# POOL's squares of a moved ahead of b, and the work around the recurrence respread, in a hybrid decoder step

## Chip, cores and metric

The kernel runs as one program on the 8 cores of a Trainium2 chip. Each core computes its own 256 tokens of the prompt, after the tokens that it needs of the others, and one sample token. The time is that of the device in microseconds, on the slowest core. Five engines run in parallel, each with its own instruction queue, worked off in program order: TensorE (PE), VectorE (DVE), ScalarE (ACT), GpSimd (POOL), and SyncE (SP), which issues the DMAs. They wait for one another by semaphores only.

## What is computed

Two layers of a decoder trunk, in fp32. Both have a 4-head cross-attention to a memory of 256 rows. The first layer has a gated linear recurrence beside it (RG-LRU, after a convolution over 4 tokens), the second a sliding-window attention with sinks. The edits lie in the first layer:

```python
hn = rmsnorm(x, norm_g[l]);  proj = hn @ w_in[l]
u, g_main, q_mem, g_mem = split(proj)
uc = causal_conv(u, conv0, conv_w, conv_b)
r = sigmoid(block_diag(uc, wa) + ba);  i = sigmoid(block_diag(uc, wx) + bx)
log_a = -8 * r * softplus(-lam);  a = exp(log_a)
b = sqrt(1 - a**2) * (i * uc)
h[t] = a[t] * h[t-1] + b[t]                    # over the whole prompt; the sample starts from h0
mem_n = rmsnorm(mem, mem_norm_g[l]);  k, v = split(mem_n @ w_mem_kv[l])
z = concat(h * silu(g_main), mem_attend(q_mem, k, v) * silu(g_mem));  x += z @ w_out[l]
```

## The kernel before

**Layout.** Channels lie on the 128 partitions, tokens along the free dimension. The model's 1024 channels are KT = 8 blocks. The recurrence needs all earlier tokens, so each core runs it over NPRE = 4 chunks of 416 tokens and a last one of 388 (the core's own tokens, their window and the sample). A tile is one channel block of one chunk; tile n is chunk n // 8, block n % 8, 40 in all (STEPS). Tokens in front of the prompt's start are zeros; `drop` sets a to zero there.

**Exact products.** Each fp32 operand is split into a high part, which ScalarE makes by a copy to fp32r, and a low part, the difference, by POOL or VectorE (`low`). A product is three passes of matmuls: high x high, high x low, low x high. One projection or one weight item is thus 8 x 3 = 24 matmuls. Weights come as items of 512 KB into 8 slots: load (SP), a gain of the norm (VectorE or ScalarE) where one is due, `w_hi` (ScalarE), `w_lo` (POOL, or VectorE for those in LOW_BY_DVE). The load of an item waits until the item 8 before it is used up.

**The recurrence stage.** Each engine runs its own loop over steps n, and the order of the work is the order written there. In step n:
- PE: `project(n)`, 24 matmuls; then `gate_products(n - 2)`, 8 small ones. At block 6 of a chunk (n = 6, 14, 22, 30) `over_partitions` follows: two matmuls with ones that sum the squares of the next chunk, for its rms.
- ACT: `gate_functions(n - 2)` (tanh, tanh, exp into a, tanh), `first_tap(n)`, in some steps the high part of the next chunk's x (`x_high`), or square roots of finished q tiles (`roots`, with a table load before and behind).
- POOL: `carry`, `drop`, `scan_input` of the tile 9 back (b: m1 times the root), `a_square(n - 2)`; then at block 1 and 2 squares of the next chunk's x, at 3 the two `square_pairs`, at 4 `tree_tops`, at 4, 5 and 6 `x_low` of two rows each.
- DVE: `u_out(n)` (projection times 1/rms), `input_gate(n - 3)` (m), `one_less_square(n - 3)` (q, needs POOL's a2), the three other taps of `conv_tap(n - 1)`, `scan(n - 10)`; at block 5 the low parts of rows 6 and 7 of the next x; reciprocals of the rms at block 7 and 0.

`project(n)` of a chunk's first block waits in the middle of its matmuls for the low parts of x, two rows by two. `gate_products(q)` wait for the taps of tile q. m1, q2 and a lie in rings of 8, 7 and 11 tiles.

**Around it.** Memory rows for layer 0 are loaded, squared by ACT (one instruction), summed by POOL (`memory_tree`), multiplied by their gain on ACT (8 instructions), and split. After the 40 steps come the query items (J_Q0, 4), the memory items (J_M0, 8: keys and values, evicted by DVE in `memory_result`), then the 12 gate items (J_G0) with the memory attention among them. For the last 8 tiles `scan_input` also folds in the sample's start: a·h0 is added to b of the last column and that a set to 0, in three small instructions behind links (a link waits for the instruction before it). END = 44; what is left of b and the scans then is done behind the loop, on POOL in one go ahead of the weights, on DVE one scan ahead of each memory eviction. SP holds the cache loads, and all weight loads behind them, until the last b.

## Time and profile before

| | |
|---|---|
| median of 3 runs | 661.57 us (660.26 to 667.04) |
| the profiled execution | 660.27 us |
| its span, slowest core | 658.5 us (cores: 655.4 to 658.5) |
| TensorE matmuls / weight loads busy | 602.3 us (91%) / 535.7 us (81%) |
| POOL / VectorE / ScalarE busy | 469.9 / 441.4 / 410.9 us |
| mean granted TensorE clock | 0.962 of full |

The stages on the slowest core: the start until 24.6 us, recurrence steps until 270, query items until 290, memory items until 329, then the gates of layer 0; its outputs start near 406, layer 1 takes the rest. A matmul's end in the profile is modelled, so a busy TensorE is not one at its peak; what counts is when groups of instructions start and what they waited for.

### The profile page before, as it was taken

The numbers are of one execution on the slowest core, as the hardware profiler recorded it, in microseconds if no ns is written. First come the engines' busy times: TensorE is split into PE (matmuls) and PEld (weight loads), VectorE is DVE, ScalarE is ACT, GpSimd is POOL, SyncE is SP. The second block draws the span as 40 slices with busy tenths as digits, with TensorE's granted clock in tenths as the row PEclk, the third lists the DMA queues.
The fourth block names the chain that finished last, engine by engine and source line by source line (L and its number), as shares of the span: only waits on it lengthen the run. The fifth ranks groups of instructions, "written<-read, shape, count | busy, mean of one in ns | idle before, by whom it ended". The sixth has DMA issues, their size and how long they took to land.

```text
span 658.5 us, 10102 instructions; the slowest of 8 cores (655.4 to 658.5 us)
## 1 busy us (share of the span) xinstructions
PE 602.3 (91%) x3804; PEld 535.7 (81%) x3804; DVE 441.4 (67%) x678; ACT 410.9 (62%) x700; POOL 469.9 (71%) x368
## 2 busy tenths in 40 slices
PE   9896999899899899793999998999899998998993
PEld 7785887787678688593999988999899997887893
DVE  6557778998998999887467675210941567999113
ACT  4485979779779799972366464342555534767520
POOL 1799578879878739999633678779499734464692
PEclk9897999899999999798899998999989988999998
DMA  8800200200200232132453242435645531222301
GB/s 232 277 1 0 106 1 0 106 1 0 99 1 0 97 97 98 62 129 96 161 196 125 92 169 92 167 129 186 196 158 185 162 125 65 97 87 75 115 14 65
DMA packets 19152, 66.96 MB, mean 102 GB/s; under 512 B 2464, under 2 KB 4384, under 8 KB 18720
## 3 DMA queue, kind: packets, MB, share of 16 engines
q1 hardware_dynamic: 19104, 66.32, 30.2%
q8 instruction: 30, 0.49, 0.3%
q14 instruction: 18, 0.15, 0.1%
HBM read 62.86 MB, written 3.46 MB: 101 GB/s over the span
## 4 chain that ended last, share of the span: by engine, by line
PE 38%; DVE 20%; POOL 16%; ACT 14%; issue 9%; DMA 2%; SPq 0%; DVEq 0%; ACTq 0%; POOLq 0%
PE bank L551 13%; PE bank L698 12%; PE bank L468 7%; POOL w_lo L1450 3%; DVE uc L1145 3%; DVE tg L1214 2%; POOL m L1531 2%; ACT P L890 2%; PE bank L520 2%; POOL x_lo L1450 2%; ACT thr L808 2%; DMA x_raw<-in_x 2%; POOL a L1513 2%; DVE h L1168 1%; DVE kvn_raw L1176 1%
## 5 line engine op out<-in xcount | busy, mean ns | idle before, releaser
L1450 POOL TENSOR_TENSOR w_lo<-w_raw,w_hi 128x1024 fp32r<-128x1024 f32 x84 | 213.4, 2556 | 75.8 <-ACT w_hi L792 72.2
L468 PE MATMUL bank<-x_hi,w_hi 128*128 128x420 f32 (+1 forms) x312 | 116.5, 373 | 3.1 <-POOL w_lo L1450 1.7
L468 PE MATMUL bank<-x_lo,w_hi 128*128 128x420 f32 (+1 forms) x312 | 110.8, 355 | 0.0
L468 PE MATMUL bank<-x_hi,w_lo 128*128 128x420 f32 (+1 forms) x312 | 110.7, 355 | 0.0
L792 ACT ACTIVATE w_hi<-w_raw 128x1024 fp32r<-128x1024 f32 x82 | 84.8, 1050 | 32.6 <-DVE w_raw L1061 23.8
L468 PEld LDWEIGHTS bank<-x_hi,w_hi 128*128 128x128 f32 x312 | 59.7, 191 | 27.8 <-issue 22.8
L1145 DVE SCALAR_TENSOR_TENSOR uc<-bank,prm,uc 128x416 f32<-128x416 f32 (+1 forms) x120 | 77.1, 642 | 2.5
L1513 POOL TENSOR_TENSOR a<-aa 128x416 f32<-128x416 f32 (+1 forms) x40 | 44.8, 1121 | 38.6 <-ACT bank L815 38.6
L808 ACT ACTIVATE thr<-bank,dvp 64x416 f32<-64x416 f32 (+1 forms) x80 | 47.9, 599 | 34.6 <-PE bank L520 33.5
L698 PE MATMUL bank<-z_hi,w_hi 128*128 128x388 f32 (+1 forms) x192 | 61.0, 318 | 2.9 <-POOL z_lo L1450 2.8
L468 PEld LDWEIGHTS bank<-x_lo,w_hi 128*128 128x128 f32 x312 | 59.9, 192 | 1.5 <-issue 0.5
L468 PEld LDWEIGHTS bank<-x_hi,w_lo 128*128 128x128 f32 x312 | 59.6, 191 | 1.1
L698 PE MATMUL bank<-z_lo,w_hi 128*128 128x388 f32 (+1 forms) x192 | 60.5, 315 | 0.0
L698 PE MATMUL bank<-z_hi,w_lo 128*128 128x388 f32 (+1 forms) x192 | 60.2, 314 | 0.0
L551 PE MATMUL bank<-x1n_hi,w_hi 128*128 128x260 f32 x192 | 56.7, 295 | 0.0
L551 PE MATMUL bank<-x1n_lo,w_hi 128*128 128x260 f32 x192 | 55.2, 288 | 0.0
L551 PE MATMUL bank<-x1n_hi,w_lo 128*128 128x260 f32 x192 | 55.1, 287 | 0.0
L520 PE MATMUL bank<-uc,bd 64*64 64x416 f32 (+1 forms) x320 | 38.6, 554 | 17.1 <-DVE uc L1145 17.1
L551 PE MATMUL bank<-mn_hi,w_hi 128*128 128x256 f32 x128 | 39.0, 305 | 10.2 <-POOL w_lo L1450 8.6
L551 PE MATMUL bank<-x_hi,w_hi 128*128 128x388 f32 x128 | 45.3, 354 | 1.4 <-DVE tg L1204 1.4
L1531 POOL TENSOR_TENSOR m<-m,q 128x416 f32<-128x416 f32 (+1 forms) x40 | 45.8, 1146 | 0.0
L1450 POOL TENSOR_TENSOR z_lo<-zf,z_hi 128x256 fp32r<-128x256 f32 (+2 forms) x24 | 22.5, 944 | 31.4 <-ACT z_hi L909 31.2
(214 smaller groups left out, 1588.5 us busy)
## 6 DMA issues: line engine op xcount, KB each, us to landing
w_raw<-in_w SPq DMA_DIRECT2D x90, 512.0 KB, 3.5
x_raw<-in_x SPq DMA_DIRECT2D x8, 840.0 KB, 8.3
mn_raw<-in_mem_T SPq DMA_DIRECT2D x2, 1024.0 KB, 5.2
x_raw<-in_x SPq DMA_DIRECT2D x2, 784.0 KB, 6.6
x_res<-in_x_res SPq DMA_DIRECT2D x1, 1552.0 KB, 8.2
ks<-in_cache_k SPq DMA_DIRECT2D x2, 512.0 KB, 5.0
vs<-in_cache_v SPq DMA_DIRECT2D x2, 512.0 KB, 5.8
out_mem_k<-mem_kT SPq DMA_DIRECT2D x2, 512.0 KB, 3.3
```

Of the source, the lines that this page charges most:

```text
L468: last = mm(U[n % 3][:, 0:w], a[i][:, k, :], b, start=(k == 0 and q == 0), stop=(k == KT - 1 and q == 2))
L520: last = mm((GR, GI)[g][q % 2][o:o + 64, 0:w], m.bd[e, i, g, :], x[e, 0:w], start=True, stop=True)
L551: last = mm(m.bank[p % 2][:, 0:n], a[s][:, k, :], b[:, k, o:o + n], start=(k == 0 and q == 0), stop=(k == KT - 1 and q == 2))
L698: last = mm(m.bank[p % 2][:, 0:w], a[s][:, b, :], z[l][:, k, :], start=(k == 0 and q == 0), stop=(k == NI - 1 and q == 2))
L792: f(m.w_hi[j % SLOTS][:, :, :], m.w_raw[j % SLOTS][:, :, :], ACT.Copy).then_inc(w_hi, 1)
L808: last = f(thr[e, 0:w], GR[q % 2][o, 0:w], ACT.Tanh, bias=m.dvp[o, i, 2:3], scale=0.5)
L890: last = f(P[0:r, b, 0:n], src, ACT.Exp, bias=m.negm[0:r, s, b:b + 1], scale=MEM_SCALE if kind in ("m", "sm") else 1.0, accum_out=m.sums[0 ...
L1145: stt(x, u[:, k + 1:k + 1 + w], prm(i, R_CW + k), x, ALU.mult, ALU.add).then_inc(*((conv, 1) if k < 3 else (uc_ready, 1)))
L1214: stt(g, m.th[0][i % 2][:, :], 1.0, g, ALU.add, ALU.mult).then_inc(g_ready, 1)
L1450: tt(dst, raw, hi.bitcast(F32), ALU.subtract).then_inc(done, 1)
L1513: tt(m.a2[q % 3][:, 0:w], a, a, ALU.mult).then_inc(a2_ready, 1)
L1531: last = tt(b, b, m.q2[:, s % RING, 0:w], ALU.mult)
```

## The change

- The two gains of input weights on POOL go to VectorE; the later input weights are shifted (U_ITEMS). The sinks' sign is turned by ScalarE at step 8. ScalarE touches Tanh once ahead of the loop.
- POOL: `a_square` ahead of `scan_input`; q then waits for b of seven tiles before. Square pairs at blocks 3 and 4, tree tops at 5. Low parts of x: rows 4-5 at block 4, 0-1 at 6, 2-3 at 7; VectorE's rows 6 and 7 at blocks 4 and 5. ScalarE makes the second half of the high parts first.
- Memory: squares and gains on POOL, high parts at steps 35 and 38.
- The first two query items stand ahead of the gate products of tiles 38 and 39; the second writes a third bank.
- The sample's start is folded in once for all tiles behind the scans (`states`). Late b are spread among the weights' low parts; late scans come behind the evictions. SP's cache loads wait for the last m1; the load of x_res also waits for the first attention result.

```diff
+U_ITEMS = {0: (3, 4), 1: (5,), 2: (6,), 3: (7,)}
+LOW_X_AT = {4: 2, 6: 0, 7: 1}
 sync_program
                 if j == J_G0 + 3:
-                    s.wait_ge(b_ready, STEPS)
+                    s.wait_ge(m1_ready, STEPS)
                 if j == J_G0 + 10:
                     s.wait_ge(scan_done, STEPS)
+                    used(s, 0)
 pe_program
                     if i == 0 and k == KT - 2:
-                        pe.wait_ge(x_lo0, c + 1)
-                    elif i == 0 and k % 2 == 0:
-                        pe.wait_ge(x_lo, 3 * c + k // 2 + 1)
+                        pe.wait_ge(x_lo0, 2 * c + 1)
+                    elif i == 0 and k < 4 and k % 2 == 0:
+                        pe.wait_ge(x_lo, 3 * c + 2 + k // 2)
...
                 if p < 2:
-                    pe.wait_ge(uc_ready, STEPS - 2 + 2 * p)
+                    pe.wait_ge(uc_ready, STEPS - 1 + p)
...
+                if n >= STEPS:
+                    item(J_Q0 + n - STEPS, P_Q0 + n - STEPS, m.x_lo[0], m.x_hi[0], NF, HIST)
                 if n >= 2:
                     gate_products(n - 2)
                 if i == 6 and c < NPRE:
                     over_partitions(ss_of_chunk(c + 1), m.sq[:, 0, 0:xwidth(c + 1)], (tree_top, c + 1))
-                if n >= STEPS:
-                    item(J_Q0 + n - STEPS, P_Q0 + n - STEPS, m.x_lo[0], m.x_hi[0], NF, HIST)
 act_program
+            f(m.spare2[:, 0:1], m.eps[:, 0:1], ACT.Tanh)
...
-                if n < 5:
-                    input_weights(n + 3)
-                if n == LAST + 2:
-                    act.wait_ge(mem_ld, 16)
-                    act.wait_ge(ss_done, ss_of_chunk(NPRE))
-                    f(m.msq[:, :, :], m.mn_raw[0][:, :, :], ACT.Square).then_inc(sq_done, 1)
+                if n == KT:
+                    act.wait_ge(sink_ld, 32)
+                    for x in (m.nsink_bc, m.nsink8):
+                        f(x[:, :], x[:, :], ACT.Copy, scale=-1.0).then_inc(sinks_turned, 1)
+                for j in U_ITEMS.get(n, ()):
+                    input_weights(j)
                 if c < NPRE:
                     if i in (3, 4):
-                        x_high(c + 1, i - 3)
+                        x_high(c + 1, 4 - i)
...
-                if n in (LAST + 4, LAST + 6):
-                    memory_gain((n - LAST - 4) // 2)
-                if n == STEPS:
-                    memory_gain(2)
-                    memory_gain(3)
-                if n >= STEPS:
-                    memory_high(n - STEPS)
+                if n in (LAST + 3, LAST + 6):
+                    memory_high((n - LAST) // 3 - 1)
 dve_program
                 v.wait_ge(a2_ready, q + 1)
+                if q >= RING:
+                    v.wait_ge(b_ready, q - RING + 1)
...
+            def states():
+                v.wait_ge(scan_done, STEPS)
+                h0, e = m.prm[:, :, R_H0], NF - 1
+                tt(m.ah0[:, 0:1], m.aa[:, RING_A - 1, e:e + 1], h0[:, 0:1], ALU.mult)
+                c_.link(tt(m.ah0[:, 1:KT], m.aa[:, 0:KT - 1, e], h0[:, 1:KT], ALU.mult))
+                c_.link(tt(m.h_fin[:, :, e], m.ah0[:, :], m.m1[:, 0:KT, e], ALU.add))
...
-                if n == 4:
-                    v.wait_ge(sink_ld, 32)
-                    nc.vector.tensor_scalar(m.nsink_bc[:, :], m.nsink_bc[:, :], -1.0, None, ALU.mult)
-                    nc.vector.tensor_scalar(m.nsink8[:, :], m.nsink8[:, :], -1.0, None, ALU.mult)
-                if n < 3:
-                    gain(n + 3)
+                for j in U_ITEMS.get(n, ()):
+                    gain(j)
...
-                if c < NPRE and i == 5:
-                    v.wait_ge(x_hi, 2 * c + 4)
-                    b, e, w = (c + 1) % 2, slice(KT - 2, KT), xwidth(c + 1)
+                if c < NPRE and i in (4, 5):
+                    v.wait_ge(x_hi, 2 * c + 3)
+                    b, e, w = (c + 1) % 2, KT - 6 + i, xwidth(c + 1)
                     low(m.x_lo[b][:, e, 0:w], m.x_raw[b][:, e, 0:w], m.x_hi[b][:, e, 0:w], x_lo0)
...
                 weights(J_M0 + 3 + t)
-                for s in late[t:t + 1]:
-                    scan(s)
                 memory_result(t)
+                if 1 <= t <= len(late):
+                    scan(late[t - 1])
 pool_program
+            def memory_squares():
+                for h in range(2):
+                    last = tt(m.msq[:, half(h), :], m.mn_raw[0][:, half(h), :], m.mn_raw[0][:, half(h), :], ALU.mult)
+                last.then_inc(sq_done, 1)
+            def memory_gain(h):
+                x = m.mn_raw[0][:, half(h), :]
+                tt(x, x, bc(m.prm[:, half(h), R_MG], M), ALU.mult).then_inc(n_raw[MEM[0]], 1)
...
-                last = tt(b, b, m.q2[:, s % RING, 0:w], ALU.mult)
-                if s >= LAST:
-                    a = m.aa[:, s % RING_A, NF - 1:NF]
-                    own.link(last)
-                    own.link(tt(m.ah0[:, :], a, m.prm[:, s % KT, R_H0:R_H0 + 1], ALU.mult))
-                    own.link(tt(b[:, NF - 1:NF], b[:, NF - 1:NF], m.ah0[:, :], ALU.add))
-                    last = nc.gpsimd.memset(a, 0.0)
-                last.then_inc(b_ready, 1)
+                tt(b, b, m.q2[:, s % RING, 0:w], ALU.mult).then_inc(b_ready, 1)
...
+                if 2 <= n < STEPS + 2:
+                    a_square(n - 2)
                 for s in b_at(n):
                     scan_input(s)
-                if 2 <= n < STEPS + 2:
-                    a_square(n - 2)
-                if n < 5:
-                    input_weights(n + 3)
-                if n in (1, 2):
-                    gain(n + 5)
...
                     if i in (1, 2):
                         squares(c + 1, i - 1)
-                    if i == 3:
-                        square_pairs(c + 1, 0)
-                        square_pairs(c + 1, 1)
-                    if i == 4:
+                    if i in (3, 4):
+                        square_pairs(c + 1, i - 3)
+                    if i == 5:
                         tree_tops(c + 1)
-                    if 4 <= i < 7:
-                        x_low(c + 1, i - 4)
+                    if i in LOW_X_AT:
+                        x_low(c + 1, LOW_X_AT[i])
...
+            late, j = b_at(END), END - (STEPS - AHEAD + 1)
+            for first, s in ((J_M0 + 5, late[0:2]), (J_M0 + 7, late[2:]), (J_G0 + AHEAD, [])):
+                for j in range(j, first):
+                    weights(j)
+                j = first
+                for q in s:
+                    scan_input(q)
```

## Rows read from the trace of the kernel before

**Rows 1.** The page: busy time of each engine, share of the span, instructions

```profile
PE 602.3 (91%) x3804; PEld 535.7 (81%) x3804; DVE 441.4 (67%) x678; ACT 410.9 (62%) x700; POOL 469.9 (71%) x368
```

**Rows 2.** Timeline (start, us, engine, line, operation [idle before]): gate products, steps 7 and 8

```profile
71.48 0.93 PE L520 MATMUL bank<-uc,bd 64*64 64x416 f32 x8
77.13 0.93 PE L520 MATMUL bank<-uc,bd 64*64 64x416 f32 x8
```

**Rows 3.** Timeline, TensorE: gate products of step 5

```profile
57.53 1.66 PE L520 MATMUL bank<-uc,bd 64*64 64x416 f32 x8 [5.14 <-DVE uc L1145]
```

**Rows 4.** Timeline, TensorE: gate products of steps 13, 15, 16; the sum in 14

```profile
105.36 0.93 PE L520 MATMUL bank<-uc,bd 64*64 64x416 f32 x8
...
111.87 0.97 PE L527 MATMUL bank<-sq,ones 128*128 128x420 f32 x2
...
119.43 1.31 PE L520 MATMUL bank<-uc,bd 64*64 64x416 f32 x8 [2.00 <-DVE uc L1145]
...
126.62 0.93 PE L520 MATMUL bank<-uc,bd 64*64 64x416 f32 x8
```

**Rows 5.** Timeline, TensorE: inside the projection of step 24, and its gate products

```profile
173.22 0.46 PE L468 MATMUL bank<-x_hi,w_hi 128*128 128x420 f32 x1 [0.77 <-POOL x_lo L1450]
...
175.71 0.93 PE L520 MATMUL bank<-uc,bd 64*64 64x416 f32 x8
```

**Rows 6.** Timeline, VectorE: q of tile 1, and the second sinks instruction

```profile
51.31 0.59 DVE L1158 SCALAR_TENSOR_TENSOR q<-a,bank 128x416 f32<-128x416 f32 x1 [3.42 <-POOL a L1513]
...
53.56 1.99 DVE L1379 TENSOR_SCALAR neg_sinks<-neg_sinks 8x2 f32<-8x2 f32 x1
```

**Rows 7.** Timeline: gate products of step 33 and POOL's a² of their tile

```profile
230.09 0.93 PE L520 MATMUL bank<-uc,bd 64*64 64x416 f32 x8 [0.57 <-DVE uc L1145]
...
234.18 0.88 POOL L1513 TENSOR_TENSOR a<-aa 128x416 f32<-128x416 f32 x1 [1.72 <-ACT bank L815]
```

**Rows 8.** Timeline, ScalarE and POOL: last gate functions of steps 12, 13; POOL's step 12

```profile
104.79 0.69 ACT L815 ACTIVATE bank<-thr,dvp 128x416 f32<-128x416 f32 x1
109.95 0.68 ACT L815 ACTIVATE bank<-thr,dvp 128x416 f32<-128x416 f32 x1
...
101.22 3.96 POOL L1486 TENSOR_TENSOR sq<-sq 128x840 f32<-128x840 f32 x2
106.14 1.08 POOL L1531 TENSOR_TENSOR m<-m,q 128x416 f32<-128x416 f32 x1
...
108.02 2.02 POOL L1491 TENSOR_TENSOR sq<-sq 128x840 f32<-128x840 f32 x1
...
111.16 2.69 POOL L1450 TENSOR_TENSOR x_lo<-x_raw,x_hi 128x840 fp32r<-128x840 f32 x1
```

**Rows 9.** Windows, TensorE (from:to, us, busy, instructions, granted clock, DMA share, GB/s)

```profile
57.00:60.00 3.00, 2.46 (x11) 0.50 0.00 0
...
120.00:124.00 4.00, 4.00 (x19) 0.59 0.96 380
```

**Rows 10.** Timeline: VectorE's scans of tiles 0 and 2, its tile 32; TensorE's step 40

```profile
91.97 1.01 DVE L1168 TENSOR_TENSOR_SCAN h<-aa,m 128x416 f32<-128x416 f32 x1
...
103.73 2.33 DVE L1168 TENSOR_TENSOR_SCAN h<-aa,m 128x416 f32<-128x416 f32 x1
...
226.42 0.57 DVE L1131 TENSOR_TENSOR bank<-bank,rstd 128x388 f32<-128x388 f32 x1
...
269.02 1.57 PE L520 MATMUL bank<-uc,bd 64*64 64x388 f32 x8 [4.66 <-DVE uc L1145]
```

**Rows 11.** Timeline: TensorE in two memory items, POOL's first late b, the weight behind

```profile
297.44 0.38 PE L551 MATMUL bank<-mn_hi,w_hi 128*128 128x256 f32 x1 [1.41 <-DVE mem_kT L1189]
...
312.50 0.55 PE L551 MATMUL bank<-mn_hi,w_hi 128*128 128x256 f32 x1 [8.62 <-POOL w_lo L1450]
...
296.21 1.67 POOL L1531 TENSOR_TENSOR m<-m,q 128x388 f32<-128x388 f32 x1
...
309.44 2.92 POOL L1450 TENSOR_TENSOR w_lo<-w_raw,w_hi 128x1024 fp32r<-128x1024 f32 x1
```

More of the change, by code:

```diff
@@ L148, in __init__ @@
         self.kw, self.vw = F("kw", [128, W]), F("vw", [128, W])
-        eps = F("eps", [128, 2])
-        self.eps, self.spare = eps[:, 0:1], eps[:, 1:2]
-        self.ah0 = F("a_h0", [128, 1])
+        eps = F("eps", [128, 3])
+        self.eps, self.spare, self.spare2 = eps[:, 0:1], eps[:, 1:2], eps[:, 2:3]
+        self.ah0 = F("a_h0", [128, KT])
         stats = F("row_stats", [128, 5, 3, 4])
@@ L283, in build @@
         sq_done, mem_tree, tree, tree_top, ss_done, rt_done, r_ready = (sem(n) for n in "sq_done mem_tree tree tree_top ss_done rt_done r_ready".split())
-        wu_g, wu_g_pool, wu_hi, wu_lo0, wu_lo, x_hi, x_lo0, x_lo = (sem(n) for n in "wu_g wu_g_pool wu_hi wu_lo0 wu_lo x_hi x_lo0 x_lo".split())
+        wu_g, wu_hi, wu_lo0, wu_lo, x_hi, x_lo0, x_lo = (sem(n) for n in "wu_g wu_hi wu_lo0 wu_lo x_hi x_lo0 x_lo".split())
         u_done, u_ev, conv0, conv, uc_ready, g_done, act_own, act_done, a2_ready, m1_ready, q2_ready, root_done, b_ready, scan_done, carried = (
@@ L309, in build, with bank_of @@
         flipped = psum[:, 4:6, :]
+        def bank_of(p):
+            return U[2] if p == P_Q0 + 1 else m.bank[p % 2]
         def full(eng, p):
@@ L550, in item @@
                     for q, (a, b) in enumerate(((m.w_hi, hi), (m.w_hi, lo), (m.w_lo, hi))):
-                        last = mm(m.bank[p % 2][:, 0:n], a[s][:, k, :], b[:, k, o:o + n], start=(k == 0 and q == 0), stop=(k == KT - 1 and q == 2))
+                        last = mm(bank_of(p)[:, 0:n], a[s][:, k, :], b[:, k, o:o + n], start=(k == 0 and q == 0), stop=(k == KT - 1 and q == 2))
                 last.then_inc(item_done, 1)
```

62 lines of the change are left out of this document (30 added, 32 removed).

## Prediction

> **What bounds the kernel now.** I read the page first: TensorE is busy for 91% of the span, and none of the other engines is near that [rows 1]. So every microsecond counts in which TensorE stands still, and I looked for those in the timeline of TensorE, from the start to 330 us, where all the edits lie. In the recurrence stage one loop step is a projection (24 matmuls) and the gate products of the tile two before it. Undisturbed, gate products follow each other by 5.65 us [rows 2], and the step with a sum over partitions takes 0.49 more (its two small matmuls). Eight steps, a chunk, would thus take 45.7 us.
>
> They take more, in five places. In front of the gate products of step 5 stands a stall of 5.14, and from these (57.53) to those of step 8 (77.13) 19.6 us pass where three steps and the sum take 17.4: 7.3 lost [rows 2, 3]. From step 8 (77.13) to 16 (126.62) it is 49.49, so 3.8 lost, with a stall of 2.00 [rows 2, 4]; from 16 to 24 (175.71) 49.09, 3.4 lost [rows 4, 5]; from there to VectorE's first instruction for tile 32 at 226.42 it is 50.7 where 45.6 would do, 5.1 lost [rows 5, 10]. From 226.42 until 269.02 VectorE sets the pace: TensorE then waits 4.66 for it [rows 10]. Last come the memory items (24 matmuls each), where TensorE stands 1.41 (an eviction queued behind a scan) and 8.62 us (POOL's low half of a weight, queued behind its last scan inputs) [rows 11].
>
> **The change part by part.**
>
> *Step 4.* The stall of 5.14 comes from VectorE: it waited 3.42 for POOL's a², then negated the sinks, from the end of q at 51.9 to 55.55, ahead of its taps [rows 6]. The sinks go to ScalarE at step 8; POOL loses its two gains of weights, which stood ahead of its a², and VectorE takes them at steps 2 and 3, where it waits for TensorE and for a². Taking them out of POOL's queue, I find a² of tile 1 about 2.5 us sooner, and VectorE's taps of tile 3 done before TensorE asks. The whole of it goes: **-7.3**.
>
> *The old losses of the chunks.* They come from VectorE being late by a step's rest (a low half of x in one piece, a scan slowed by POOL [rows 10], waits for a²). The low half is now split over two steps. More important, any longer stall of TensorE elsewhere gives VectorE time to catch up. All of 3.8 + 3.4 + 5.1 goes: **-12.3**.
>
> *The sum over partitions.* TensorE's place for it stays: right behind the gate products of steps 6, 14, 22, 30. POOL's tree tops, which it waits for, move from step 4 of the chunk to step 5, behind that step's a² and b. Before, in the second chunk, POOL had done them at 111.16 and TensorE came at 111.87: 0.7 us to spare [rows 4, 8]. Now POOL's step 13 begins with a², which needs the gate functions, which need the gate products of step 13 (105.36 on this time line, 6.51 before the sum [rows 4]). A chain of one step, free of any queue, is: gate products to a² 4.09 [rows 7], a² 0.84, b 1.04, tree tops 3.14 (108.02 to 111.16) [rows 7, 8]. That is 9.11, so TensorE waits at least 2.6. ScalarE is later than that here, because of the square-root table and the high halves: it ends this tile at 110.63, 5.27 after the gate products [rows 8], 1.2 more. And POOL has its own queue: in step 12 it can begin only at 105.48, when ScalarE's tile ends [rows 8], and then does a² 0.9, b 1.05, one pair of squares 2.0 and a low half 2.6, until 112.1; then carry, a², b and tops, until about 117.5. TensorE waits **5.6**, in the last chunk, with narrower tiles, 5.3. In the first chunk there is no b and the step comes earlier: TensorE would come at 57.53 - 5.14 + 5.65 + 0.86 = 58.9 [rows 3], and by the prices above POOL's tops end near 62.0 (two halves of squares, a weight's low half and a low half of x are ahead of them) and not before 60.5: **3.2**, at least 1.6. Together **+19.7** (least: 1.6 + 3 x 2.6 = 9.4).
>
> *The low halves of x.* Their order becomes rows 4-5 (step 4), 0-1 (step 6), 2-3 (step 7); before it was steps 4, 5, 6. The projection that opens the next chunk now waits for the last of them at its seventh matmul. In the kernel before even the step-6 place was already late: TensorE stalls 0.77 for POOL's x_lo [rows 5]. Now this low half stands one step later, in POOL's queue behind a² and b of step 7, and that a² needs the gate products that TensorE issues just before the projection. From the start of these gate products it is 4.09 to a², 0.84, 1.04, and 2.0 to 2.7 for the low half [rows 7, 8]: 8.0 to 8.7. TensorE is there after 0.9 for the gate products and six of the 24 matmuls in the other 4.8 of a step, at 2.1 [rows 2]. It waits 5.9 to 6.6, and no load or backlog makes this shorter, since the chain starts at TensorE itself. I take 6.1 three times, and 4.9 in the first chunk (no b): **+23.2**.
>
> *The clock.* Behind the stalls of 5.14 and 2.00 the granted clock was 0.50 and 0.59 (the 1.2 GHz level) [rows 9]. Its price: from 119.43 to 126.62 a step took 7.19 instead of 5.65, 1.5 us [rows 4]. Eight new stalls, all but one of 5 us or about, by 1.6: **+12.8**; least 0 (behind 0.77 at 173.22 nothing was lost).
>
> *POOL's a² ahead of b.* q may be written only when b of seven tiles before is done, and the change adds that wait, so VectorE now waits for the later of the two, and POOL does both in the same step as before. Nothing is gained for q; b waits for ScalarE where it used to run in the gap. Queued behind q on VectorE are the three taps, for which TensorE waits. In the first four chunks the new stalls cover it. In the last chunk VectorE has no gap to cover it.
>
> *The last chunk.* The memory's squares (two halves) and gains (two) are four POOL instructions of 128x1024; a POOL subtraction of that shape took 2.92 at its slowest here [rows 11]. On ScalarE the same work lay beside TensorE's path, so taking it off gives nothing. POOL has gaps for them, so the least is nothing; the most is that VectorE stands for all four, 11.7. Working through steps 33 to 37 with the prices of a² and b, I estimate b late for q twice, by 1 to 1.5 each: **+2.5**. A scan took 1.01 alone and 2.33 while POOL added pairs of squares [rows 10]. The Trainium skill (SBUF — State Buffer, "SBUF: two separate sides") says that VectorE and GpSimd share a pair of ports under an exclusive lock, so that the loser stands still for the whole instruction of the other; by this rule the work moved to POOL would cost the upper bound, and the sum would be 9 us more. The slowed scan agrees with it, but in this stretch POOL's instructions meet mostly PSUM reads of VectorE, so I stay near the low end.
>
> *Query items.* The first one now stands ahead of the gate products but waits for the same taps, so the 4.66 stays [rows 10]; the order changes, not the sum. The gate functions of the last two tiles move back by one item, into what follows, where POOL's and VectorE's queues have that much room.
>
> *The tail.* Five tiles' b, each with small a·h0 instructions behind links, held POOL from 296.21 to 309.44 [rows 11]; without them they take 5 x 1.04, and two weights' low halves are done ahead of the last three. The item that waited finds its weight, and evictions come ahead of scans: 1.41 and 8.62 go, with 2.0 of low clock behind (an estimate from the 1.5 above; a weight's 24 matmuls are all in it): **-12.0**. VectorE's evictions, six scans, low halves and gains nearly fill what is left, so some 3 us may come back; I keep 12.0. The cache loads, waiting for m1 instead of the last b, free the weight stream behind them on SyncE's queue earlier. The later stages are untouched and shift as a whole.
>
> **Sum.** -7.3 - 12.3 + 19.7 + 23.2 + 12.8 + 2.5 - 12.0 = +26.6. The profiled execution took 660.27 (its span is 658.5), so 686.9; the median of the runs is 661.57, 1.3 above, within their spread (660.26 to 667.04).
>
> **The rivals.**
> 1. *Both waits at full length*, as summed: 686.9, with its own range 676 to 697 by the terms' bounds. For it: the chain starts at TensorE and its links are measured. Chance 0.70.
> 2. *Waits at their least, clock kept*: 9.4 + 22.6 of waits, none of the clock, none in the last chunk: -19.6 + 32.0 - 12.0 = +0.4, 660.7, no change. Against it: even the stall of 2.00 brought the clock down [rows 9]. Chance 0.13, with what lies between.
> 3. *The clock stays low from one wait to the next* (they lie two steps apart): two steps at the low level instead of part of one, some 3 us more at each of four boundaries, 698.9. From 119.43 to 126.62 a single step lost only 1.5, so it came back within one, which speaks against it. Chance 0.12.
> 4. *Faster: VectorE's backlog swallows the waits.* If VectorE bounds the chunks and is far behind when TensorE stops, the stalls cost nothing, the old 12.3 stays, and -7.3 and -12.0 are left: 641.0. It decides from about 11 us of backlog per chunk. Its taps feed TensorE's gate products one step later, so it can't be more than about a step (5.65) behind. Chance 0.05.
>
> **How the numbers follow.** The likeliest is the first, 686.9. The range, 668 to 700, leaves out the fourth, most of the second and the upper tail of the third, some 0.2. About 1% is what a measurement of this kernel can tell from no change (655 to 668): faster by more 0.05, within it 0.09, slower by more 0.86.
>
> **What the profile after would show.** TensorE's waits: four for the sum over partitions released by POOL's sq (about 3, then 5 to 6), four inside the chunk's first projection released by POOL x_lo (about 5, then 6), each with a granted clock near 0.5 behind it; chunks of about 61 us from second to third; no neg_sinks on VectorE and no stall near 52 us; no stall of 8.6 in the memory items. I am wrong if the chunks take under 50 us, if POOL ends its tops before the gate products of step 6, or if the waits for x_lo stay under 3 us.

## The result, and the profile after

The change made the kernel slower: 713.44 us (712.66 to 714.58, 4 runs) against 661.05 on the same chip (four runs by now), a ratio of 1.078 with a 95% interval of [1.074, 1.082]. The forecast was 686.9, with a range of 668 to 700. Times in this text are medians of executions in the chip's faster state; in some executions one die shows a lower granted clock and the kernel takes longer (692.1 us in one of e3), and the expectations below count these in where they occurred, so that e3 is 671.2 there and 670.2 here. The profiled execution has a span of 711.8 us (before 658.5), so 53.3 us are to be explained, and the working behind the forecast accounts for 26.6.

The page of the kernel after, busy time of each engine, to hold against [rows 1]:

```profile
PE 618.9 (87%) x3804; PEld 549.1 (77%) x3804; DVE 452.8 (64%) x685; ACT 406.7 (57%) x694; POOL 473.8 (67%) x346
```

The matmuls are the same 3,804, but take 16.6 us more, which is the clock, and 87% instead of 91% of the span. TensorE's eight new waits, in the timeline:

```profile
64.26 1.07 PE L536 MATMUL bank<-sq,ones 128*128 128x420 f32 x1 [3.81 <-POOL sq L1495]
...
79.05 0.72 PE L477 MATMUL bank<-x_hi,w_hi 128*128 128x420 f32 x1 [4.66 <-POOL x_lo L1457]
...
125.62 1.07 PE L536 MATMUL bank<-sq,ones 128*128 128x420 f32 x1 [6.31 <-POOL sq L1495]
...
141.73 0.72 PE L477 MATMUL bank<-x_hi,w_hi 128*128 128x420 f32 x1 [5.94 <-POOL x_lo L1457]
...
189.41 1.07 PE L536 MATMUL bank<-sq,ones 128*128 128x420 f32 x1 [6.45 <-POOL sq L1495]
...
204.52 0.72 PE L477 MATMUL bank<-x_hi,w_hi 128*128 128x420 f32 x1 [6.00 <-POOL x_lo L1457]
...
251.14 1.68 PE L536 MATMUL bank<-sq,ones 128*128 128x392 f32 x2 [6.02 <-POOL sq L1495]
...
267.50 0.69 PE L477 MATMUL bank<-x_hi,w_hi 128*128 128x392 f32 x1 [5.96 <-POOL x_lo L1457]
```

Four waits for the sum over partitions (together 22.6 us) and four for a low half of x (22.6), where [rows 4, 5] show none for the sum and at most 0.77 for x_lo. The clock behind them, in windows that begin where a wait ends (from:to, length, busy, instructions, granted clock, DMA share, GB/s), first after, then before behind its stalls of 5.14 and 2.00:

```profile
64.30:73.00 8.70, 8.70 (x35) 0.71 0.00 0
79.00:87.00 8.00, 7.95 (x35) 0.75 0.01 5
125.60:134.00 8.40, 8.38 (x34) 0.69 0.00 0
141.70:150.00 8.30, 8.27 (x31) 0.63 0.01 2
189.40:198.00 8.60, 8.59 (x39) 0.83 0.01 2
204.50:213.00 8.50, 8.48 (x35) 0.72 0.00 1
251.10:260.00 8.90, 8.86 (x34) 0.66 0.01 3
267.50:276.00 8.50, 8.50 (x41) 0.81 0.18 62
```

```profile
57.50:66.00 8.50, 8.46 (x41) 0.75 0.00 0
119.40:128.00 8.60, 8.57 (x43) 0.80 0.50 193
```

A window's length times what its clock lacks of 1 is the time lost: 8.7 x 0.29 = 2.5 for the first. All eight together give 18.7 us, 2.3 each (1.5 to 3.1). The stall of 5.14 in the kernel before cost 2.1 by the same reading, the one of 2.00 only 1.7.

Where the 53.3 us lie, by the same marks in both kernels:

| stretch | before | after | more | forecast |
|---|---|---|---|---|
| start to the gate products of step 8 | 77.13 | 84.50 | 7.4 | 4.0 |
| to those of step 16 | 49.49 | 63.66 | 14.2 | 11.1 |
| to those of step 24 | 49.09 | 62.15 | 13.1 | 11.5 |
| to VectorE's tile 32 (226.42, 272.57) | 50.71 | 62.26 | 11.6 | 9.5 |
| to the last long wait for uc (269.02, 324.72) | 42.60 | 52.15 | 9.6 | 2.5 |
| from there to the end | 389.5 | 387.1 | -2.4 | -12.0 |

### The profile page after: what moved, and what is told of

The parts are those of the page before. It is cut to its first block, busy times and chain, and to the rows that moved or that the text cites. A ratio compares the mean times of both kernels' runs of the same rounds, so it can differ in the third digit from the quotient of the medians.

```text
span 711.8 us, 10115 instructions; the slowest of 8 cores (706.8 to 711.8 us)
## 1 busy us (share of the span) xinstructions
PE 618.9 (87%) x3804; PEld 549.1 (77%) x3804; DVE 452.8 (64%) x685; ACT 406.7 (57%) x694; POOL 473.8 (67%) x346
## 4 chain that ended last, share of the span: by engine, by line
PE 39%; DVE 18%; POOL 16%; ACT 15%; issue 9%; DMA 1%; DVEq 0%; SPq 0%; ACTq 0%; POOLq 0%
PE bank L709 11%; PE bank L477 11%; PE bank L562 11%; POOL x_lo L1457 3%; POOL w_lo L1457 3%; POOL a L1527 2%; ACT P L891 2%; ACT thr L816 2%; PE bank L529 2%; DVE tg L1226 2%; DVE h_fin L1172 2%; ACT bank L823 1%; POOL m L1545 1%; DMA w_raw<-in_w 1%; DVE kvn_raw L1186 1%
## 5 line engine op out<-in xcount | busy, mean ns | idle before, releaser
L477 PE MATMUL bank<-x_hi,w_hi 128*128 128x420 f32 (+1 forms) x312 | 124.4, 399 | 24.2 <-POOL x_lo L1457 22.6
L477 PE MATMUL bank<-x_lo,w_hi 128*128 128x420 f32 (+1 forms) x312 | 116.5, 374 | 0.0
L477 PE MATMUL bank<-x_hi,w_lo 128*128 128x420 f32 (+1 forms) x312 | 115.9, 372 | 0.0
L1527 POOL TENSOR_TENSOR a<-aa 128x416 f32<-128x416 f32 (+1 forms) x40 | 38.7, 967 | 99.3 <-ACT bank L823 99.2
L477 PEld LDWEIGHTS bank<-x_hi,w_hi 128*128 128x128 f32 x312 | 64.4, 206 | 50.2 <-POOL x_lo L1457 23.9
L477 PEld LDWEIGHTS bank<-x_lo,w_hi 128*128 128x128 f32 x312 | 64.7, 207 | 2.6 <-issue 1.4
L477 PEld LDWEIGHTS bank<-x_hi,w_lo 128*128 128x128 f32 x312 | 63.9, 205 | 1.4
L1125 DVE TENSOR_TENSOR bank<-bank,rstd 128x420 f32<-128x420 f32 x32 | 19.2, 600 | 68.7 <-PE bank L477 68.7
L1545 POOL TENSOR_TENSOR m<-m,q 128x416 f32<-128x416 f32 (+1 forms) x40 | 50.3, 1261 | 0.0
L1457 POOL TENSOR_TENSOR z_lo<-zf,z_hi 128x256 fp32r<-128x256 f32 (+2 forms) x24 | 22.6, 944 | 32.7 <-ACT z_hi L910 32.6
L562 PE MATMUL bank<-x_lo,w_hi 128*128 128x388 f32 x128 | 44.1, 345 | 0.0
```

The costliest lines, as they stand in the source:

```text
L477: last = mm(U[n % 3][:, 0:w], a[i][:, k, :], b, start=(k == 0 and q == 0), stop=(k == KT - 1 and q == 2))
L562: last = mm(bank_of(p)[:, 0:n], a[s][:, k, :], b[:, k, o:o + n], start=(k == 0 and q == 0), stop=(k == KT - 1 and q == 2))
L1125: tt(u[:, 0:XC], u[:, 0:XC], r[:, :], ALU.mult).then_inc(u_ev, 1)
L1457: tt(dst, raw, hi.bitcast(F32), ALU.subtract).then_inc(done, 1)
L1527: tt(m.a2[q % 3][:, 0:w], a, a, ALU.mult).then_inc(a2_ready, 1)
L1545: tt(b, b, m.q2[:, s % RING, 0:w], ALU.mult).then_inc(b_ready, 1)
```

## The experiments

Every time is a median with its ratio to the kernel before on the same chip, and the 95% interval of that ratio. The edits are made to the changed kernel, unless another is named. Some runs that are compared ran on different chips; where their intervals overlap, the text says so.

**The two moves of the chunks, alone and together.** The tree tops go back to step 4 of a chunk (e1), the low halves of x to steps 5 and 6, still in the changed order (e2), and both (e3):

```diff
-                    if i == 5:
+                    if i == 4:
                         tree_tops(c + 1)
...
-LOW_X_AT = {4: 2, 6: 0, 7: 1}
+LOW_X_AT = {4: 2, 5: 0, 6: 1}
```

> The changed kernel with POOL's tree tops back at step 4 of a chunk; all else as changed. Theory W (the new waits of TensorE are the loss: idle time plus the low clock behind it): the four waits for the sum over partitions, 3.81 + 6.31 + 6.45 + 6.02 = 22.6 us, go, with some 8 of low clock; the waits for x_lo stay and hide most of the old lateness of VectorE. 713.4 - 30.6 + 2 = 685. Rival D (VectorE and POOL bound the chunks by their work and by standing in each other's way, TensorE's waits are only where it shows): little changes, 705 or more.

> The changed kernel with the low halves of x at steps 4, 5, 6 of a chunk instead of 4, 6, 7; tree tops stay at step 5. Theory W: the four waits for x_lo, 4.66 + 5.94 + 6.00 + 5.96 = 22.6 us, go, with some 8 of low clock behind them: 713.4 - 30.6 = 683. Rival D: 705 or more.

> Both of these at once: tree tops at step 4 and low halves at steps 4, 5, 6. Theory W: both kinds of waits and their clock go, 61 us, and the old losses of the chunks by a late VectorE, some 11 us, come back since no long wait hides them: 713.4 - 61 + 11 = 663, level with the kernel before. Rival D: above 690.

Measured: 694.8 (1.050 [1.045, 1.054]), 681.0 (1.030 [1.025, 1.035]), and 670.2 (1.013 [1.005, 1.020]) with both. So the tree tops are worth 18.7 us, the low halves 32.5, both 43.3: the two waits are most of the loss, as the theory had it, but 7 us more stay than it expected of the third run, 670 for 663, and 10 of the first, 695 for 685. In the third run the sums wait 0.90 to 2.00 instead of about 6, the first projection 1.7 to 1.8, and a gate product between them 1.4 to 1.5 for VectorE, so the two parts by themselves add up to more than both together. Of its 9.9 us over the kernel before in the trace (668.4 against 658.5), the chunks hold 3.9 at the fourth sum (214.69 against 210.75), the last chunk 9.8 (68.1 against 58.3 from that sum to the last long wait), and the stretch behind gives 3.8 back.

**TensorE kept busy in the waits.** Idle matmuls are put ahead of the eight waits. They write the bank of the sum over partitions, so TensorE first waits until its value has been read; nothing else is changed.

```diff
+                        if c and k == 2:
+                            pe.wait_ge(rt_done, c + 1)
+                            fill(c % 2, i, w, 20 if c == 1 else 26)
                         pe.wait_ge(x_lo, 3 * c + 2 + k // 2)
...
-                pe.wait_ge(*ready)
                 if event > 1:
                     pe.wait_ge(rt_done, event - 1)
+                if 1 < event <= NPRE + 1:
+                    fill((event - 2) % 2, 6, XC, 16 if event == 2 else 28)
+                pe.wait_ge(*ready)
```

> The changed kernel with idle matmuls in TensorE's queue in front of each of the eight waits, into the bank of the sum over partitions whose value has been read: 16 and 28 ahead of the sums, 20 and 26 ahead of the seventh matmul, each about 0.19 us, so that they fill most of the wait and end before it does. It computes nothing new. Theory W says that the low clock behind the waits costs 2.2 us each, 17 in all: 713.4 - 17 = 696. Rival: the clock behind a wait is hidden by VectorE's or ScalarE's pace, 711 to 715.

Measured: 696.2 (1.053 [1.047, 1.058]), 17.2 us faster than the changed kernel, though TensorE still stands for GpSimd in all eight places, 0.49 to 1.42 us behind the idle matmuls. The windows at the same places (after the second sum's wait, and after the second x_lo's):

```profile
120.30:129.00 8.70, 8.70 (x46) 1.00 0.19 43
...
134.00:142.50 8.50, 8.45 (x47) 1.00 0.01 3
```

The clock stays at its upper level. That is the clock's term, measured: 17.2 us, where the forecast had 12.8.

**The memory's squares and gains back on ScalarE** (on top of the third run; its tree and low halves one step later, as before).

```diff
+                if n == LAST + 2:
+                    act.wait_ge(mem_ld, 16)
+                    act.wait_ge(ss_done, ss_of_chunk(NPRE))
+                    f(m.msq[:, :, :], m.mn_raw[0][:, :, :], ACT.Square).then_inc(sq_done, 1)
...
-                if n == LAST + 1:
-                    memory_squares()
...
-                if n in (LAST + 2, LAST + 4):
-                    memory_gain((n - LAST - 2) // 2)
```

> Both moves of the chunks undone as in the run before it (671.2), and the memory's squares and gains back on ScalarE, its tree and low halves one step later, as before. Left of the change: the halves of the pair sums spread, a^2 ahead of b, the gains of the first steps, the query items, the tail. In the run before it the last chunk took 68.1 us from the fourth sum over partitions (214.69) to the last long wait (282.76), against 58.3 in the kernel before (210.75 to 269.02): 9.8 us more. Theory M (GpSimd's 1,024-element operations for the memory are what holds up the last chunk: they are ahead of b, for which q waits 1.47 and 0.90 us, and run beside VectorE's scans and gains, which take 2.0 to 3.4 us there against 1.1 to 2.0): the last chunk comes back to 59 to 61, the time is 662 to 664. Rival Q (the query items among the last gate blocks, or a^2 ahead of b, hold it up): no more than 3 us come back, 668 to 671.

Measured: 670.1 (1.013 [1.008, 1.017]), the same as with the memory on GpSimd (670.2). That is the rival's number, but not its reason. TensorE's timeline, first of this run, then of the run with both moves undone:

```profile
278.58 0.69 PE L562 MATMUL bank<-x_hi,w_hi 128*128 128x388 f32 x1 [5.68 <-DVE uc L1158]
...
304.30 0.39 PE L562 MATMUL bank<-mn_hi,w_hi 128*128 128x256 f32 x1 [3.92 <-DVE mn_lo L1077]
```

```profile
282.76 0.69 PE L562 MATMUL bank<-x_hi,w_hi 128*128 128x388 f32 x1 [7.03 <-DVE uc L1142]
...
304.89 0.36 PE L562 MATMUL bank<-mn_hi,w_hi 128*128 128x256 f32 x1 [0.94 <-issue]
```

The last chunk did become shorter, 63.3 instead of 68.1 us from the fourth sum (215.30) on, so the memory's work on GpSimd does hold it up, but the memory's low half is then ready later and the first memory item waits 3.92 for it. The gain of one stretch is given back in the next.

**The pair sums (e6), and the order of a² and b (e7)**, each on top of the run with both moves undone.

```diff
-                    if i in (3, 4):
-                        square_pairs(c + 1, i - 3)
+                    if i == 3:
+                        square_pairs(c + 1, 0)
+                        square_pairs(c + 1, 1)
...
+                for s in b_at(n):
+                    scan_input(s)
                 if 2 <= n < STEPS + 2:
                     a_square(n - 2)
-                for s in b_at(n):
-                    scan_input(s)
```

> Both moves of the chunks undone as in the earlier run (671.2), and in addition both halves of the pair sums again in the fourth step of a chunk. The memory stays on GpSimd. In that earlier run each sum over partitions still waited 1.67 to 2.00 us, a gate product behind it 1.4 to 1.5 for VectorE, and the x_lo 1.7 to 1.8, where the kernel before waited about 2.1 and 0.8; its sums stand 5.4 and 3.2 us ahead of the kernel before's and then 0.5 and 3.9 behind. Theory P (the second half of the pair sums in the step of the tree's top is what is left of the late sum): these three chunks lose 3 us less each, the time is 661 to 663. Rival B (the waits come from b behind a^2 on GpSimd, for which q waits up to 2.99 us): no change, 670 to 672.

> Both moves of the chunks undone as in the earlier run (671.2), and b ahead of a^2 again in each step of GpSimd. My forecast priced this order at nothing, since q waits for both, whichever comes last: 670 to 672. Rival: the order itself costs, because the wait of q for b (2.99 us at 219.05, 1.47 at 249.37, 0.90 at 257.57) is longer than the one for a^2 that it replaced (1.09 and 0.35 in the kernel before): 664 to 668. A second rival is that a^2 first was a gain: above 673.

Measured: 667.4 (1.009 [1.006, 1.011]) and 662.9 (1.001 [0.997, 1.004]). The pair sums are worth 2.8 us, between theory and rival, and with an interval that overlaps that of the run it starts from. The order is worth 7.3, where my forecast had nothing and the rival 664 to 668. GpSimd's timeline in the step before a sum, first with a² ahead, then with b ahead:

```profile
100.47 1.01 POOL L1527 TENSOR_TENSOR a<-aa 128x416 f32<-128x416 f32 x1 [1.00 <-ACT bank L823]
101.44 1.45 POOL L1545 TENSOR_TENSOR m<-m,q 128x416 f32<-128x416 f32 x1
102.84 2.00 POOL L1489 TENSOR_TENSOR sq<-sq 128x840 f32<-128x840 f32 x1
104.92 1.99 POOL L1494 TENSOR_TENSOR sq<-sq 128x840 f32<-128x840 f32 x1
```

```profile
98.33 1.08 POOL L1545 TENSOR_TENSOR m<-m,q 128x416 f32<-128x416 f32 x1
100.41 1.10 POOL L1527 TENSOR_TENSOR a<-aa 128x416 f32<-128x416 f32 x1 [1.01 <-ACT bank L823]
101.48 2.00 POOL L1489 TENSOR_TENSOR sq<-sq 128x840 f32<-128x840 f32 x1
103.56 2.02 POOL L1494 TENSOR_TENSOR sq<-sq 128x840 f32<-128x840 f32 x1
```

a² waits for ScalarE until the same moment in both (100.4). b's inputs are long there; ahead of a² it is done in the gap (98.33), behind it it stands after the wait, and everything else in GpSimd's queue comes 1.36 us later (102.84 against 101.48). The sum over partitions then waits 1.84 instead of 0.56, and the sums of the last chunks drift apart: 214.69 against 208.99.

**The same order in the full change.**

> The changed kernel (713.4) with one thing undone: b ahead of a^2 again in each of GpSimd's steps. With the chunks' moves already undone this order was worth 8.2 us (671.2 to 663.0), where my forecast had put nothing. Theory O (a^2 waits for ScalarE's last gate function, and the b behind it, whose inputs are there, leaves GpSimd's idle time and is executed behind that wait, with all that GpSimd has behind it 1.07 us later): in the changed kernel GpSimd waits 6.96 us for a^2 at 137.60 and the x_lo for which TensorE stands idle comes behind it, so each of the four chunks gets 1.1 us back there and some of the clock, and the last chunk 2 to 3 as before: 704 to 708. Rival: the long waits of the changed kernel hide the order, the sum's tops being in another step: 711 to 714.

Measured: 698.9 (1.055 [1.049, 1.060]), 14.5 us back, more than the theory's 6 to 9. TensorE's second pair of waits in this run:

```profile
123.47 1.77 PE L536 MATMUL bank<-sq,ones 128*128 128x420 f32 x2 [5.06 <-POOL sq L1495]
...
137.59 0.72 PE L477 MATMUL bank<-x_hi,w_hi 128*128 128x420 f32 x1 [4.92 <-POOL x_lo L1457]
```

I had counted one of the two waits only. Both are shorter by about one b (6.31 to 5.06, 5.94 to 4.92), and so in each chunk but the first, where no b is due yet: six times, 7.1 us together. By the last long wait (313.16 against 324.72) 11.6 us are back, 3.4 of them in the last chunk. The changed kernel's row that corresponds, with b behind the longest wait of GpSimd and the x_lo that TensorE stands for behind b:

```profile
137.60 1.14 POOL L1527 TENSOR_TENSOR a<-aa 128x416 f32<-128x416 f32 x1 [6.96 <-ACT bank L823]
138.71 1.06 POOL L1545 TENSOR_TENSOR m<-m,q 128x416 f32<-128x416 f32 x1
139.73 1.95 POOL L1457 TENSOR_TENSOR x_lo<-x_raw,x_hi 128x840 fp32r<-128x840 f32 x1
```

**What is left when all of that is undone, and its parts.** e8 takes e3, e5, e6 and e7 together. On top of e8, e10 also puts the low halves in the old order (with the halves of ScalarE and VectorE and TensorE's waits to match), e11 undoes part of the tail (the places of the late b's, the scans and `states`), e12 puts the query items behind the gate products; their diffs in this order:

```diff
-LOW_X_AT = {4: 2, 5: 0, 6: 1}
+LOW_X_AT = {4: 0, 5: 1, 6: 2}
...
-            for first, s in ((J_M0 + 5, late[0:2]), (J_M0 + 7, late[2:]), (J_G0 + AHEAD, [])):
...
+            for s in b_at(END):
+                scan_input(s)
...
-                if n >= STEPS:
-                    item(J_Q0 + n - STEPS, P_Q0 + n - STEPS, m.x_lo[0], m.x_hi[0], NF, HIST)
                 if n >= 2:
                     gate_products(n - 2)
+                if n >= STEPS:
+                    item(J_Q0 + n - STEPS, P_Q0 + n - STEPS, m.x_lo[0], m.x_hi[0], NF, HIST)
```

> Everything undone that the other runs take one by one (tree tops, low halves of x, pair sums, memory's squares and gains, a^2 ahead of b): what is left of the change are the gains of the input weights and the sinks in the first nine steps, the two query items ahead of their gate products, the states and the last scans and b later. If the parts add up: the kernel before, less about 5.4 us that the first sum over partitions came earlier with (60.59 against 65.99), less 3.5 of the tail (375.2 us from the last long wait to the last sum, against 378.7): 651 to 654, faster than the kernel before. Rival: the earlier start is given back in the chunks, whose pace GpSimd sets (59 us a chunk), or the query items cost what the tail gives: 658 to 662.

> The run with the parts undone one by one (660.9) and in addition the low halves of x as in the kernel before: pairs 0, 1, 2 in that order, both tiles of VectorE in one instruction, ScalarE's halves in the old order. What is left of the change: gains and sinks of the first steps, query items, tail. In the run that it starts from, three chunks still take 149.9 us between the first and the fourth sum (60.97 to 210.84), against 144.8 in the kernel before (65.99 to 210.75): the gate product waits 1.9 us and the first x_lo 1.1 to 1.9 us, where the kernel before waits 2.1 and 0.8 or nothing. Theory L (the first projection of a chunk now needs the second of GpSimd's low halves, and not the first): 5 us come back, 655 to 657, faster than the kernel before. Rival: the waits come from VectorE's backlog, which the order leaves as it is: 660 to 662.

> The run with the parts undone one by one (660.9), and in addition the tail as before: all b's left over at once on GpSimd ahead of the memory's low halves, each late scan ahead of its memory eviction, the states behind the loop. My forecast had given the tail -12.0 us, of which up to 3 might come back. From the last long wait to the first gate item the kernel before takes 60.0 us (269.02 to 328.99) and the run that this starts from 54.0 (270.34 to 324.32), but the gate items then take 83.6 us (324.32 to 407.93) against 77.3 (328.99 to 406.32). Theory T (the gain in the memory's items is given back in the gate items, as the last scans are only moved): the undone tail gives the same time, 660 to 662. Rival (as forecast): 8 to 12 slower, 669 to 673.

> The run with the parts undone one by one (660.9), and in addition the two query items behind the gate products of their steps again. My forecast priced that order at nothing. The first query item there waits 5.30 us for VectorE's uc, where the gate product of the kernel before waits 4.66 for the same, and the gate functions of the last two blocks then come 5.2 us later than in the kernel before, behind each item: ScalarE waits 5.47 us at 277.18, the last scans and the memory's low half with them (TensorE waits 2.89 us at 293.94 for it). Theory I (late gate functions delay the memory's low half): 2 to 3 faster, 658 to 659. Rival (as forecast): no change, 660 to 662.

Measured: e8 660.9 (0.997 [0.994, 1.001]), above its expected 654 and inside its rival's 658 to 662. e10 654.9 (0.988 [0.984, 0.992]): 6.0 us, most of what was missing in e8, are the order of the low halves, by which a chunk's first projection needs GpSimd's second one. e11 663.6 (1.002 [0.999, 1.005]): 2.7 us for what it undoes, with overlapping intervals. It doesn't undo all: the sample's start stays folded in once, so that GpSimd has no small instructions between its late b's, and SyncE's waits stay as changed. TensorE waits 2.77 us for the weight's low half in e11 where the kernel before waits 8.62 [rows 11]:

```profile
312.19 0.36 PE L562 MATMUL bank<-mn_hi,w_hi 128*128 128x256 f32 x1 [2.77 <-POOL w_lo L1473]
```

e12 658.4 (0.992 [0.989, 0.995]): the query items ahead cost 2.5, again with overlapping intervals; e13 against e10, below, gives 3.9 for the same edit. In e8 the memory's first item waits as below; with the items behind this wait is gone:

```profile
293.94 0.48 PE L562 MATMUL bank<-mn_hi,w_hi 128*128 128x256 f32 x1 [2.89 <-DVE mn_lo L1077]
```

**The last chunk and the tail.** e13 is e8 with e10's and e12's edits; e14 is the same with the memory's squares and gains on GpSimd. e15 is the changed kernel with short low halves on GpSimd. It leaves out seven eighths of each, so its output is wrong; it is there for its time only:

```diff
                     g.wait_ge(w_hi, j + 1)
-                    low(m.w_lo[s][:, :, :], m.w_raw[s][:, :, :], m.w_hi[s][:, :, :], w_lo)
+                    t = 1 if j < J_G0 + AHEAD else KT
+                    low(m.w_lo[s][:, 0:t, :], m.w_raw[s][:, 0:t, :], m.w_hi[s][:, 0:t, :], w_lo)
...
-                    for q, (a, b) in enumerate(((m.w_hi, hi), (m.w_hi, lo), (m.w_lo, hi))):
+                    for q, (a, b) in enumerate(((m.w_hi, hi), (m.w_hi, lo), (m.w_hi if k and j < J_G0 + AHEAD else m.w_lo, hi))):
```

> The run with low halves in the old order (655.3) and in addition the query items behind the gate products (worth 2.3 us in another run, 660.9 to 658.6). What is left of the change: the gains and sinks of the first nine steps and the tail. If both add up: 652 to 654, ratio to the kernel before 0.985 to 0.989. Rival: the items' order gives nothing once the chunks have their old pace: 655 to 656.

> As the run beside it (e13), but with the memory's squares and gains on GpSimd as the change has them. My forecast priced this move at +2.5 us of VectorE's and GpSimd's time in the last chunk and named 9 more if the two engines shut each other out. Theory M (GpSimd's wide operations hold up b and lengthen VectorE's scans and gains in the last chunk): 4 to 6 us slower than the run beside it. Rival N (what the last chunk loses, the memory items win, as their inputs come earlier; the one pair of runs so far gave 1 us): within 2 us of it.

> The changed kernel (713.4) with GpSimd's low half made of only one eighth of the weights for the streamed items ahead of the fifth gate item, and TensorE reading the high half in place of the seven eighths that are missing (so many products are of the wrong operand; their number and shapes are the same). Theory P (VectorE's wide operations are slow while GpSimd's wide ones run): the gains at 310.00, 317.98 and 371.49, 3.30 to 3.35 us beside a low half of 3.03 to 3.11, fall to 1.2 to 2.0, the scans among the memory items from 2.5 to 1.0 to 1.5, about 4 us come back in the last chunk and 4 to 6 in the tail: 703 to 706. Rival (their durations come from elsewhere): the gains stay over 3 us and the time over 710.

Measured: e13 651.1 (0.985 [0.984, 0.987]), below its 652 to 654, so the items' order is worth 3.9 here, clear of noise. e14 654.0 (0.990 [0.988, 0.991]): the memory's move costs 3.0 us by itself, between the two theories. Its last chunk is 5.0 us longer than that of e13 (64.05 against 59.10 from the fourth sum to the last long wait), and 2.1 are won back behind it. e15 699.2 (1.058 [1.056, 1.060]), 14.2 us back, more than either said. VectorE's gains of a weight in the last chunk, first in the kernel before:

```profile
258.25 1.78 DVE L1061 TENSOR_TENSOR w_raw<-w_raw,prm 128x1024 f32<-128x1024 f32 x1
...
264.39 1.19 DVE L1061 TENSOR_TENSOR w_raw<-w_raw,prm 128x1024 f32<-128x1024 f32 x1
```

Then one gain with GpSimd beside it, in the changed kernel and in e15:

```profile
310.00 3.34 DVE L1058 TENSOR_TENSOR w_raw<-w_raw,prm 128x1024 f32<-128x1024 f32 x1
...
309.15 3.11 POOL L1457 TENSOR_TENSOR w_lo<-w_raw,w_hi 128x1024 fp32r<-128x1024 f32 x1
312.20 1.18 POOL L1549 COPY carry<-h 128x1 f32<-128x1 f32 x1
```

```profile
308.13 1.41 DVE L1058 TENSOR_TENSOR w_raw<-w_raw,prm 128x1024 f32<-128x1024 f32 x1
...
307.29 1.18 POOL L1457 TENSOR_TENSOR w_lo<-w_raw,w_hi 128x128 fp32r<-128x128 f32 x1
```

And the memory items, the changed kernel first, then e15:

```profile
369.11 2.46 DVE L1172 TENSOR_TENSOR_SCAN h_fin<-aa,carry,m 128x387 f32<-128x387 f32 x1 [0.22 <-DVE mem_vT L1201]
371.49 3.35 DVE L1058 TENSOR_TENSOR w_raw<-w_raw,prm 128x1024 f32<-128x1024 f32 x1
```

```profile
360.01 1.02 DVE L1172 TENSOR_TENSOR_SCAN h_fin<-aa,carry,m 128x387 f32<-128x387 f32 x1 [0.22 <-DVE mem_vT L1201]
360.95 1.20 DVE L1058 TENSOR_TENSOR w_raw<-w_raw,prm 128x1024 f32<-128x1024 f32 x1
```

The same gain takes 3.34 or 1.20, the same scan 2.46 or 1.02. In the changed kernel the gain ends at 313.34, which is the end of GpSimd's low half (312.26) and then 1.1, about what a gain takes alone: the ends fit a gain that stood still until GpSimd was done, not one that ran slowly. And GpSimd's copy of one column, 0.18 us elsewhere (141.62 in the changed kernel), takes 1.18 and ends with the gain. The spans of the two traces differ by 15.1 us (711.8 against 696.7): 2.9 in the last chunk, 3.1 in the memory items, 3.9 in the gate items behind them. The rest, 2.7 ahead of the fourth sum and 2.5 behind the gate items, lies where the edit changes nothing and is left out of the reading; the 9.9 that remain are what the theory gave, 8 to 10. GpSimd is also free sooner in e15, so not all of this is VectorE's, and no run separates the two.

## Why the prediction was wrong

The direction, the places of the eight waits and their releasers came out as forecast; the size was half. Term by term:

- **Sum over partitions, +19.7, and low halves, +23.2.** They measure 22.6 and 22.6. The sum waits were 6.0 to 6.5 instead of 5.3 to 5.6; the chain for x_lo, which starts at TensorE itself, was priced within 0.6. Undoing both gives 43.3, with the clock behind them.
- **The old losses, -12.3, and step 4, -7.3.** Only 1.6 us of small waits remain in the first chunk of the changed kernel (1.15 at 36.44, 0.44 at 48.23) and none in the others, and e13 has its first sum at 60.69 where the kernel before has 65.99. No VectorE work on the sinks, no stall at 52.
- **The clock, "eight new stalls by 1.6", +12.8: mis-sized.** It measures 18.7 by the windows and 17.2 by the filled waits. The price was taken from one step behind the stall of 2.00, the cheaper of the two whose windows stand above; the window behind the 5.14 gives 2.1, and the eight new ones 1.5 to 3.1.
- **"a² ahead of b", priced at nothing for the first four chunks because "the new stalls cover it": failed.** It is worth 14.5 us in the changed kernel. The step said that b "waits for ScalarE where it used to run in the gap", and then asked only what q gains. What stands behind b in GpSimd's queue, the tree tops and the low halves, is what TensorE stands for. The 1.04 of b was inside both chains of the forecast, so some six of the 14.5 are in its waits already, under another name; the last chunk (3.4 in e9) and what the clock gives back are not.
- **The last chunk, "+2.5 ... so I stay near the low end": failed.** It lost 9.6. In the changed kernel VectorE's gains at 310.00 and 317.98 take 3.34 and 3.30, where the kernel before has 1.8 and 1.2, the weights' low halves of GpSimd beside them 3.11 and 3.06. The forecast's own 2.5, b late for q twice, came nearly as priced: q waits 1.47 at 291.31 and 0.91 at 299.52. The Trainium skill (SBUF — State Buffer, "SBUF: two separate sides") has the pair of ports as an exclusive lock, held for a whole instruction by whoever started first; the ends at 312.26, 313.34 and 313.38 agree with that to a tenth. By that rule the forecast named 9 us more for the memory's work; measured are 7.1 more, but not for that work alone. The argument against it, that VectorE reads PSUM there, holds for the taps (1.27 for two in both kernels) but not for the weight gains and scans, which read SBUF. e13 and e14 price the memory's move at 5.0 in this chunk and 3.0 in all, e9 the late b at 3.4 in this chunk, e15 the wide low halves at 2.9. The three overlap (they add up to 11.3, and 9.6 were lost), and how they share the loss stays open.
- **The tail, -12.0, "some 3 may come back; I keep 12.0": failed.** It gave 2.4. From the last long wait to the first gate item the changed kernel gained 8.2 (51.80 against 59.97): the stall of 8.62 is gone [rows 11]. Then it lost 4.8 in the gate items (82.15 against 77.33), where the transposed memory values come late (a wait of 2.25 for ScalarE at 383.27) and the clock falls with it (0.80 from 383.3 to 392.0), and 0.9 later. Two things stood against the 12.0. The forecast had five late b's in 5 x 1.04; they take 9.25:

```profile
355.54 3.65 POOL L1545 TENSOR_TENSOR m<-m,q 128x388 f32<-128x388 f32 x2
...
362.16 5.60 POOL L1545 TENSOR_TENSOR m<-m,q 128x388 f32<-128x388 f32 x3
```

  And the scans, low halves and gains of VectorE between the evictions are up to three times as long beside GpSimd's work (scans 1.02 to 2.48, gains 1.98 and 3.35). That these are the next limit is an inference, for which e15 speaks: with the low halves short, 3.9 us come back in the gate items. The whole tail by itself no run undoes: e11 prices a part at 2.7, and e13, with the query items and the memory's work as before, takes 383.9 us from the last long wait to the end, 5.6 less than the kernel before.
- **The query items, 0.** They cost 2.5 (e12 against e8) or 3.9 (e13 against e10, the clearer pair), and that lies in the tail's stretch too: the gate functions of the last two tiles come one item later, and with them the memory's low half.

The misses add up: 10.0 in the chunks (clock 5.9, sums 2.9, the rest small waits, with x_lo 0.6 less), 7.1 in the last chunk, 9.6 in the tail, together 26.7. In the last chunk and in the tail the value taken lay at the favourable end of what the forecast itself named.

Rival 2 (660.7) fell with 45.2 us of waits where it had 32.0, and a clock at 0.63 to 0.83 behind them, and rival 4 (641.0) with waits that TensorE paid in full. Rival 3 (698.9) had the clock low from the sum's wait to that for x_lo; it was back at 0.96 from 134 to 138 us, ahead of the wait that ends at 141.73:

```profile
134.00:138.00 4.00, 1.79 (x14) 0.96 0.54 183
```

## What to carry to other kernels

On an in-order engine, put what is ready ahead of what waits: an instruction behind a wait pays the whole wait, and so does all that is queued behind it. Here one swap of two 1 us instructions was worth 14.5 us. Before work is moved to GpSimd, look for what VectorE does wide in SBUF at that time: here each was held up by the other. And when a large stall is taken out, price the next limit, not the stall: 8.2 us were won and 5.7 given back two stages later. The parts of this change that hold (e13: the gains and sinks of the first steps, the later scans, b's and states), without the others, beat both kernels: 651.1 us, 1.5% faster than before and 62 us below the changed kernel.

## What the runs showed that I had not expected

- A TensorE wait of 3.81 to 6.45 us cost 1.5 to 3.1 us in clock beside its own length, one of 2.00 us 1.7, and the longest (6.45) cost the least: in these windows the price doesn't follow the length of the wait. Filling the waits with idle matmuls gave back 17.2 us.
- A copy of one column on GpSimd (0.18 us alone) took 1.18 beside VectorE's wide gain, and in e15 one eighth of a low half took 1.18 beside a scan (307.29) and 0.46 elsewhere (357.56): each of the two engines holds up the other, and small instructions pay most for their size.
